# Third layer's triangular solve: the inverse is made by transposing its updated transpose, in place of its own product

## The edit

The product that corrects `X` goes, and with it VectorE's subtraction from `X`. The product that corrects `XT` stays. After VectorE has subtracted it, TensorE transposes the new `XT` and ScalarE copies that to `X`. On TensorE the transposes stand behind the odd slot's recurrence and preparation work and ahead of its projection; on ScalarE the copy stands ahead of the projection's copy.

```diff
         def inverse_products(h, l):
             pe.wait_ge(self.bc, 6 * h + l - 1)
             if l == 2 and h:
-                pe.wait_ge(self.wdc, h)
                 pe.wait_ge(self.u0s, h)
-
-            def x_product(t):
-                n, cols = chunk_len(t), chunk_cols(t)
-                return nc.tensor.matmul(self.place(1, (3, 16), t), s.XT[0:n, h % 2, cols], s.BX[0:n, cols],
-                                        start=True, stop=True)
 
             def xT_product(t):
...
-            if self.chunks(l)[0] == 0:
-                x_product(0)
-                xT_product(0)
-            if l < LEVELS:
-                for t in range(1, CH):
-                    ins = x_product(t)
-                ins.then_inc(self.xx, 1)
-            for t in range(1, CH):
+            for t in self.chunks(l):
                 ins = xT_product(t)
             ins.then_inc(self.xt, 1)
+
+        def inverse_transposes(h, l):
+            pe.wait_ge(self.xts, 6 * h + l - 1)
+            if l == 2 and h:
+                pe.wait_ge(self.wdc, h)
+            for t in self.chunks(l):
+                n, cols = chunk_len(t), chunk_cols(t)
+                ins = nc.tensor.transpose(self.place(1, (3, 16), t), s.XT[0:n, h % 2, cols], s.ident[0:n, 0:n])
+            ins.then_inc(self.xx, 1)
...
                 if hf is not None and g in fold:
                     fold[g](hf)
+                if hs is not None and g % 2 and self.level(g) < LEVELS:
+                    inverse_transposes(hs, self.level(g))
                 if hp is not None and g in self.PIECE:
                     project(hp, self.PIECE[g])
...
+        def copy_inverse(h, l):
+            act.wait_ge(self.xx, 5 * h + l - 1)
+            if self.chunks(l)[0] == 0:
+                nc.scalar.copy(s.X[0:N_META, h % 2, self.first], ps[0:N_META, 3, 16:16 + N_META])
+            nc.scalar.copy(s.X[:, h % 2, self.main], ps[:, 1, :]).then_inc(self.xs, 1)
...
                     if g == 10:
                         copy_first(hf)
+                if hs is not None and g % 2 and self.level(g) < LEVELS:
+                    copy_inverse(hs, self.level(g))
                 if hp is not None:
...
         def inverse(h, l):
-            if l < LEVELS:
-                if l == 2:
-                    dve.wait_ge(self.x1c, h + 1)
-                subtract(h, l, s.X, 1, 16, self.xx, 5 * h + l - 1, self.xs)
             subtract(h, l, s.XT, 2, 32, self.xt, 6 * h + l - 1, self.xts)
```

More of the change, by code:

```diff
@@ L1760, in __init__ @@
          self.tk, self.kd, self.tv, self.vb, self.b1, self.x1, self.x1T, self.x1c) = (sem("df_" + n) for n in names)
-        names = ("level", "bx", "bx_copied", "x", "xT", "x_subtracted", "xT_subtracted", "u0", "u0_scaled", "wT",
+        names = ("level", "bx", "bx_copied", "x_transposed", "xT", "x_copied", "xT_subtracted", "u0", "u0_scaled", "wT",
                  "wT_copied")
```

## The program it belongs to

```python
def gated_delta_rule(q, k, v, g, beta):
    ...
    lower = jnp.where(tril_strict, jnp.einsum('bhnid,bhnjd->bhnij', kb, k) * decay, 0.0)
    system = lower + jnp.eye(c, dtype=jnp.float32)
    rhs = jnp.concatenate([v * beta[..., None], kb * jnp.exp(gc)[..., None]], -1)
    sol = lax.linalg.triangular_solve(system, rhs, left_side=True, lower=True)
    u_base, w_dec = sol[..., :dv], sol[..., dv:]
    ...
```

## Where the time went without the edit

| | before |
|---|---|
| time, median of 3 runs | 3381.19 us (3381.13 to 3385.32) |
| profiled execution | 3382.21 us, its span 3380.4 us |
| TensorE busy | 3155.4 us (93%) |
| VectorE busy | 1364.7 us (40%) |
| ScalarE busy | 818.3 us (24%) |
| subtractions from `X` (third layer) | 40, median 669 ns |
| subtractions from `XT` (third layer) | 48, median 670 ns |

### Its profile

The page is one execution under the profiler, slowest core; times in us unless marked ns, Lnnn a source line. Parts: engine busy times, 40 slices in busy tenths (PEclk is TensorE's granted clock), DMA queues, the critical chain, the costliest instruction groups (busy, mean ns, idle before and its releaser), DMA issues. The chain is left out here.

```text
span 3380.4 us, 35788 instructions
## 1 busy us (share of the span) xinstructions
PE 3155.4 (93%) x13406; PEld 1805.8 (53%) x13406; DVE 1364.7 (40%) x3204; ACT 818.3 (24%) x2252; POOL 485.4 (14%) x785
## 2 busy tenths in 40 slices
PE   8599999999999996999999999978999999678699
PEld 1245555555555543455555555536888886344374
DVE  0334544544644434133333334333555655242431
ACT  0103333333323320022332323211122221031131
POOL 0122321221321000212121111000011110010000
PEclk9699999999999997999999999997999999789899
DMA  8310101101004004120211103113120110222001
GB/s 299 101 50 26 50 25 39 37 25 50 25 28 147 1 3 133 52 73 26 75 50 50 51 33 127 47 43 93 26 51 26 26 51 1 66 77 78 25 1 50
DMA packets 135379, 189.09 MB, mean 56 GB/s; under 512 B 26356, under 2 KB 62356, under 8 KB 135204
## 3 DMA queue, kind: packets, MB, share of 16 engines
q1 hardware_dynamic: 135112, 186.72, 17.0%
q10 hardware_dynamic: 96, 0.10, 0.0%
HBM read 177.11 MB, written 9.68 MB: 55 GB/s over the span
## 5 line engine op out<-in xcount | busy, mean ns | idle before, releaser
L422 PE MATMUL a_psP<-a_w,a_uT 128*128 128x512 f32 x1536 | 696.6, 599 | 3.1 <-DVE a_uT L279 3.1
L1139 PE MATMUL b_psP<-b_w,b_uT 128*128 128x512 f32 x1024 | 461.6, 600 | 4.8 <-DMA b_w<-b_w_in 4.8
L422 PEld LDWEIGHTS a_psP<-a_w,a_uT 128*128 128x128 f32 x1536 | 280.4, 191 | 318.0 <-issue 314.4
L1139 PEld LDWEIGHTS b_psP<-b_w,b_uT 128*128 128x128 f32 x1024 | 188.4, 190 | 226.8 <-issue 226.8
L658 DVE TENSOR_REDUCE a_small<-a_psS 128x1 f32<-128x768 f32 (+1 forms) x192 | 140.8, 775 | 401.2 <-PE a_psS L450 401.2
L1831 PE MATMUL d_ps<-d_uT,d_w 128*128 128x264 f32 x1024 | 242.0, 390 | 13.9 <-DVE d_yT L2192 8.6
L1831 PEld LDWEIGHTS d_ps<-d_uT,d_w 128*128 128x128 f32 x1024 | 190.7, 191 | 48.8 <-DVE d_yT L2192 10.6
L1355 DVE TENSOR_REDUCE b_small<-b_psS 128x2 f32<-128x512 f32 x64 | 44.3, 692 | 411.4 <-PE b_psS L1191 411.4
L571 ACT ACTIVATE a_e<-a_psS,a_small 128x768 f32<-128x768 f32 (+1 forms) x192 | 144.0, 754 | 139.1 <-DVE a_small L658 138.6
L1284 ACT ACTIVATE b_e<-b_e,b_small 128x256 f32<-128x256 f32 x128 | 64.3, 503 | 320.1 <-DVE b_small L1369 320.1
L472 PEld LDWEIGHTS a_psO<-a_v,a_pT 128*128 128x128 f32 x896 | 115.1, 192 | 45.9 <-issue 45.9
(11 more groups left out here) (397 smaller groups left out, 4813.0 us busy)
## 6 DMA issues: line engine op xcount, KB each, us to landing
a_w<-a_w_in SPq DMA_DIRECT2D x16, 2048.0 KB, 8.2
b_w<-b_w_in SPq DMA_DIRECT2D x16, 2048.0 KB, 8.2
a_w<-mod_w SPq DMA_DIRECT2D x8, 2048.0 KB, 8.2
d_w<-a_w_in SPq DMA_DIRECT2D x32, 512.0 KB, 6.9
a_uT<-mod_w SPq DMA_DIRECT2D x4, 2048.0 KB, 8.5
b_bias<-bias_table SPq DMA_DIRECT2D x64, 128.0 KB
a_w<-a_w_out SPq DMA_DIRECT2D x2, 2048.0 KB, 7.8
b_w<-b_w_out SPq DMA_DIRECT2D x2, 2048.0 KB, 8.4
```

The costliest lines, as they stand in the source:

```text
L422: ins = nc.tensor.matmul(s.psP[:, x % 2, :], s.uT[:, a, t * P:(t + 1) * P], w[:, a, :], start=(a == 0), stop=(a == KD - 1))
L1139: ins = nc.tensor.matmul(s.psP[:, x % 4, :], lhsT, rhs, start=(a == 0), stop=(a == KD - 1))
```

## Measured

Run time went up by 0.92%.

The kernel after takes 3414.31 us (median of four runs, 3408.80 to 3414.83), against 3381.16 us for the kernel before in the same runs. The ratio is 1.0092, with a 95% interval of 1.0075 to 1.0110: it is slower by about 33 us. The profiled execution took 3414.15 us, its span 3412.3 us.

The account below looks back on a forecast made before the run. TensorE was taken to set the pace. Losses of 3.8 us per head for six heads and perhaps 2 each for the last two made 27 us; some 5 come back, leaving about 22: 3403 us, range 3388 to 3418.

Parts of the forecast that it names:

- second update, third update: TensorE's order ahead of the projection, where VectorE is prompt: an estimated loss of 0.3 us.
- TensorE sets the pace here: Third layer: TensorE is busy for 48.88 of 50 us, VectorE for half; TensorE's issue and new waits count.
- VectorE is behind in the fourth update: Fourth update: VectorE, behind with keys, convolution and SiLU, subtracts late; the projection starts 3.0 us later.
- ScalarE's copy hides behind the projection: ScalarE: the added copy of 0.57 us hides behind the 3.42 us projection that follows.
- Forecast were 2 for each: Last two heads, without projections of a later head: each loses perhaps 2 us.
- the first update gains 0.5 us: First update of a head: gains 0.5 us, since the decay products stand between.
- the fifth update loses 0.7 us: Fifth update: the projection's start goes from 2698.88 to 2699.6, 0.7 us later, behind subtraction and transposes.
- six heads lose alike, 3.8 us each: Six heads with projections: the five updates' gains and losses come to 3.8 us lost per head.
- 5 us come back as older waits shrink: TensorE's older waits in the same turn, such as 0.96 us in the fifth update, shrink: some 5 us back.
- the saved products are worth 18 us: TensorE: 0.97 us of weight loads become 0.53 of transposes, 40 times 0.44 us, some 18 us less work.
- The strongest way to the other side: VectorE, rid of 40 subtractions, is early enough that stalls shrink below 0.44 us: about 3368 us; faster had chance 0.09.

## Review

### Why the prediction was right, and where its terms were off

The prediction was 3403 us, slower, with a range of 3388 to 3418; measured were 3414.31 us. The main cause of the outcome is the one forecast: the new transposes stand in TensorE's order ahead of a projection that needs nothing of them, and wait for VectorE's subtraction from `XT`. That is 37.5 us of new waits in the trace of after. In the solves as a whole TensorE is idle for 35.3 us more and busy for only 3.6 us less, which is the loss of 31.7 us there. With the two long waits of each head taken away, transposes and copies left in, the kernel took 3384.29 us, the time of before (0.9999, 0.9990 to 1.0009); with only the wait added to the kernel before, it took 3419.21 us (1.0111, 1.0087 to 1.0135).

Step by step, by the times between one projection and the next in the turn of the fifth head, before (2648.76 to 2713.73) and after (2671.78 to 2740.04). An update is one level's correction of the inverse:

| from a turn's start or the last projection to the projection that follows | before | after | change | forecast |
|---|---|---|---|---|
| first update | 11.79 us | 10.03 us | -1.76 us | -0.5 us |
| second update | 9.45 us | 9.54 us | +0.09 us | +0.3 us |
| third update | 12.76 us | 13.10 us | +0.34 us | +0.3 us |
| fourth update | 7.79 us | 10.98 us | +3.19 us | +3.0 us |
| fifth update | 8.33 us | 9.76 us | +1.43 us | +0.7 us |
| to the end of the turn | 14.85 us | 14.85 us | 0 | 0 |

This turn is 3.3 us longer, near the 3.8 forecast per head, and that is partly luck: the first update gave 1.26 us more than forecast, and the fifth took 0.73 more. The turns of the second to fourth head are 4.65 to 4.87 us longer.

- That TensorE sets the pace here and that its order decides: right. VectorE lost 40 subtractions and ScalarE gained 40 copies, and by their amount neither decided the time: with the two long waits away, it was that of before.
- That VectorE is behind in the fourth update, and the projection starts 3.0 us later: right, 3.19 us in this turn, 2.58 to 3.19 in the six. More than half of the wait behind it is VectorE's backlog: with two convolution steps and a SiLU moved behind the subtraction, the wait fell from 3.31 to 1.48 us and the kernel to 3394.17 us.
- That ScalarE's copy hides behind the projection: right where there is one. In the seventh head's turn, without projections, the next level's products start only behind it, and that turn is 1.8 us longer (40.19 to 41.97 us); the last is 1.5 us longer (66.69 to 68.21). Forecast were 2 for each.
- That the first update gains 0.5 us, as the decay products stand between: the transposes indeed wait for nothing there. But the change lies between a gain of 1.76 us and a loss of 0.91 (11.88 to 12.79 us in the second head), as a stretch at half clock falls into it or not.
- That the fifth update loses 0.7 us: too little in this turn, 1.43. Of that, 1.22 us is not the wait but the fourth update's projection, at 4.64 in place of 3.42 us; in the second head, without this drop, the fifth update loses 0.21.
- That six heads lose alike, 3.8 us each: off. The first head loses 7.6 us (57.62 to 65.20 from its first level to its solved products). It has no recurrence of an earlier head to put between product and transposes: its second and third update wait 0.85 us each, where later heads wait 0.27 and 0.52. That is about 1 us; most of the rest lies in its first update, 0.83 us longer, and its fifth, 2.43 us longer, of which 1.68 are the fourth update's projection at 5.10 us. The next five lose 20.8 us together, 4.2 each.
- That 5 us come back as older waits shrink: the largest part of the shortfall. Those for `BX` and `XT` shrank from 6.8 to 0.2 us, but 4.2 us of new waits behind ScalarE's copy took their place. The turns lost 31.7 us with whatever came back already in it, against 27 forecast before this deduction.
- The slower clock had no term in the sum: the 1024 instructions of the projections were busy for 242.0 us before and 249.2 after. With the wait alone added to the kernel before, TensorE was busy for 11.8 us longer in the solves with the same products.
- That the saved products are worth 18 us: the 184 instructions went, but over the program the weight loads' busy time fell only by 12 us (1805.8 to 1793.8), the matmuls' by 0.3. The strongest way to the other side, a VectorE early enough to let this gain show, did not come about: even with the two long waits of each head taken away the kernel was at the time of before, not under it.

So the mechanism and its largest term held, and the sum was 11 us short (22 forecast, 33 measured). In the solves 31.7 us stand against those 22: some 5 us that did not come back, 3.8 for the first head and 1.8 for the next five, less 0.7 for the last two, and within these the clock.

### What to carry to other kernels

Where one engine runs in order and sets the pace, count not only the work that a change puts on it, but what each new instruction waits for and what independent work stands behind it: here 0.53 us of transposes in place of 0.97 us of products made the kernel slower, because they needed a result of another engine first. Before such a swap, look in the timeline at what the other engine has in its own order at that point, since its backlog (here keys, convolution and SiLU) becomes the wait. What a wait costs can be had cheaply by putting it alone into the old kernel, and by letting the new instructions read something that is ready. It can be more than the idle time: here the wait put alone into the old kernel made TensorE idle for 27.6 us longer and slower by another 11.8.

### What the runs showed of the hardware that was not expected

TensorE's clock falls from the one level to the other (2.4 to 1.2 GHz) for part of a stretch behind the long wait: in the kernel after the granted clock was 0.50 of full speed from 2714.70 to 2716.10 and 1.00 from 2718.00 to 2720.30. With TensorE idle for 2.8 to 3.1 us, the projection that follows took 4.63 to 5.10 us in place of 3.42 in five heads of six, in the kernel after as in the kernel before with only the wait added; in each of the two the one head left had such a wait and no drop. With part of VectorE's work moved behind the subtraction and an idle time of 1.3 us or less by the matmuls' ends, and with the long wait filled with matmuls, it took 3.42 in all six heads. The Trainium skill, "TensorE: Matmul & The Clock Gate", Part 1, says that the gate is set "based on how busy the PE has been recently"; the filled wait agrees.

The other place of a drop is older: in each turn of the kernel before that has them, it follows the twenty one-column matmuls that sum squares, at the first update. The profile shows TensorE busy up to that drop, for 2.20 of 2.20 us from 2653.00, at a granted clock of 1.00. Weight loads of the two sets of products in the kernel before, where 0.97 us is usual for either:

```profile
2655.47 1.78 PEld L1921 LDWEIGHTS d_ps<-d_BX,d_XT 128*128 128x128 f32 x8
2657.13 1.69 PEld L1926 LDWEIGHTS d_ps<-d_XT,d_BX 128*128 128x128 f32 x8
```

In the kernel after, the products and the transposes of the first update in two heads, the second and the fifth:

```profile
2468.87 1.94 PEld L1920 LDWEIGHTS d_ps<-d_XT,d_BX 16*16 16x16 f32 x10
...
2474.31 0.84 PEld L1933 LDWEIGHTS d_ps<-d_identity,d_XT 16*16 16x16 f32 x5 [0.23 <-issue]
...
2678.27 1.11 PEld L1920 LDWEIGHTS d_ps<-d_XT,d_BX 16*16 16x16 f32 x10
...
2681.32 0.53 PEld L1933 LDWEIGHTS d_ps<-d_identity,d_XT 16*16 16x16 f32 x5
```

The second head pays at the first update, and the fifth does not, though both come after a head with a drop in the fourth update. From a turn's start to the first update's projection it takes 11.79 to 11.91 us before and 10.03 to 12.79 after, in the second to sixth head. What decides where the drop falls stays open.
